# Two blocks on two token tiles: where the second block of tile 0 begins among the expert rows of tile 1, and the hand-over of the residual by halves

## The edit

The step at which `ahead` begins goes from 140 to 133, with `WIDER`, the row from which the ninth slot is used, from 150 to 143; `AHEAD`, the 2.35 steps for each row, stays. `finish(0)` goes from step 136 to 131. `finish` adds the four quarters of the residual in another order, so that the first 512 columns of all tokens are complete after two of the four additions. In `turn_x` TensorE waits for each half of the residual by itself, and in `project` the first four of the eight matmul steps of the first chunk wait only for the first half of the transposed input, the last four for the second. This holds for all layers of both tiles. The residual's own halves come from `total` in the first layer and from the additions of `project_out` in the second.

```diff
--- before.py
+++ after.py
@@ -1289,7 +1289,7 @@
 class Peer:
 
 
-    NI, RD, FEW, WIDER = QT * PH, 3, 37, 150
+    NI, RD, FEW, WIDER = QT * PH, 3, 37, 143
 
     def __init__(self, t, room, rows, slots):
         NI = self.NI
@@ -1433,7 +1433,7 @@
     def finish(self, T):
         t = self.t
         t.dve.wait_ge(*self.spent.at((T + 1) * PH * TOPK))
-        for r, c in QUARTERS:
+        for r, c in ((0, 0), (1, 0), (0, 1), (1, 1)):
             x = t.X[HALF * r:HALF * (r + 1), T, c * 512:(c + 1) * 512]
             t.dve.tensor_tensor(x, t.PS[2 * T + r][HALF * c:HALF * (c + 1), :], x,
                                 ALU.add).then_inc(*self.total.add())
@@ -1454,7 +1454,7 @@
                 self.share(it + 1)
             if n in self.choices:
                 self.choose(*self.choices[n])
-            if n == PH * TOPK + 8:
+            if n == PH * TOPK + 3:
                 self.finish(0)
             yield
         self.finish(1)
@@ -1610,8 +1610,8 @@
     banks = (L.pa, L.po)
 
     def pe():
-        t.pe.wait_ge(*L.done["x"])
         for h, free in ((0, L.free.get(0)), (1, L.po_free)):
+            t.pe.wait_ge(*L.done["x", h])
             if free is not None:
                 t.pe.wait_ge(*free)
             for k in range(4):
@@ -1642,6 +1642,7 @@
             t.dve.tensor_tensor(L.xt[:, 4 * h:4 * h + 4, :], banks[h][:, :].rearrange("p (k m) -> p k m", k=4),
                                 bc(t.col(gain)[:, 4 * h:4 * h + 4], P), ALU.mult).then_inc(*placed.add())
         L.free[0], L.po_free, L.done["xt"] = placed.at(1), placed.at(2), placed.at(2)
+        L.done["xt", 0] = placed.at(1)
         yield
 
     return led(L, pe(), act(), dve())
@@ -1793,6 +1794,7 @@
         t.dve.tensor_copy(L.xt[:, 0:4, :], banks[0][:, :].rearrange("p (k m) -> p k m", k=4)).then_inc(*placed.add())
         yield
         L.done["xt"] = placed.at(2)
+        del L.done["xt", 0]
         yield
 
     def act():
@@ -1831,13 +1833,16 @@
             while not t.w.ready(T, matrix, c):
                 yield
             i = t.w.take(T, matrix, c, n)
+            halves = j == 0 and ("xt", 0) in L.done
             if j == 0:
-                t.pe.wait_ge(*L.done["xt"])
+                t.pe.wait_ge(*L.done["xt", 0] if halves else L.done["xt"])
             t.w.wait(t.pe, i)
             pa, free = banks[j % nb], emptied[j - nb] if j >= nb else before.get(j % nb)
             if free is not None:
                 t.pe.wait_ge(*free)
             for k in range(KT):
+                if k == KT // 2 and halves:
+                    t.pe.wait_ge(*L.done["xt"])
                 ins = t.pe.matmul(pa[:, 0:n], L.xt[:, k, :], t.w.at(i, k, 0, n), start=k == 0, stop=k == KT - 1)
                 if k == KT - 1:
                     ins.then_inc(*summed.add())
@@ -2779,7 +2784,8 @@
     ev = Even(t, near, far)
     od = Odd(t, near, far, ev)
     for L, at in zip(lanes, (len(QUARTERS), QT * len(QUARTERS))):
-        L.done["x"] = peer.total.at(at)
+        L.done["x"] = L.done["x", 1] = peer.total.at(at)
+        L.done["x", 0] = peer.total.at(at - 2)
     lanes[1].other = lanes[0]
     ahead = second_block(lanes[0], (lambda: lambdas(t, ev), lambda: even_layer(lanes[0], ev, EVEN_PACE[0]),
                                     lambda: odd_layer(lanes[0], od, ODD_PACE[0])), out)
@@ -2791,7 +2797,7 @@
             t.pool.wait_ge(*t.attn_ready[1])
             peer.gathers(peer.FEW, peer.WIDER)
             peer.whole = True
-        if n == 140:
+        if n == 133:
             assert 1 in t.scores_ready
             for engine in (t.pe, t.dve, t.act, t.sp, t.pool):
                 engine.wait_ge(*t.scores_ready[1])
@@ -2802,7 +2808,7 @@
             t.sp.dma_start(t.count[0][:, :], dram["count"][:, P:]).then_inc(t.bias_in, 16)
             for a, m in ((od.cbias[0][:, :, :], "cbias0"), (od.pe_in[:, :, :], "phi_pe"), (od.w2[:, :, :], "phi_w2")):
                 t.sp.dma_start(a, dram[m]).then_inc(t.bias_in, 16)
-        if n > 140:
+        if n > 133:
             owed += AHEAD
             while owed >= 1.0:
                 owed -= 1.0
```

## The program it belongs to

```python
def first_block(x, ...):
    ...
        h = h + mixed @ w_out[l]
        h = h + peer_ffn(rms_norm(h, norm2_g[l]), ...)     # meta tokens are cut off behind it

def peer_ffn(h, w_query, sub_keys, peer_u, peer_v):
    ...     # idx: 8 heads x 16 experts for each token, g: their softmax
        u_sel = peer_u[idx]
        act = gelu(einsum('chkd,cd->chk', u_sel, hc)) * g
        v_sel = peer_v[idx]
        return einsum('chk,chkd->cd', act, v_sel)

def even_layer(x, ln, w_in, ...):                          # odd_layer has the same outer form
    h = rmsnorm(x, ln)
    ... = split_cols(h @ w_in, EVEN_SPLITS)
    ...     # two causal attentions over the tokens so far
    mixed = concatenate([oa * silu(az), ob * silu(bz)])
    return x + mixed @ w_out

def second_block(x, ...):
    x = even_layer(x, ...)
    x = odd_layer(x, ...)
    return x
```

## Baseline

| what | value |
|---|---|
| median of 3 runs | 1145.33 us (1145.16 to 1158.63) |
| profiled execution | 1147.96 us, span 1146.1 us |
| PE busy | 939.9 us (82%) |
| DVE busy | 732.8 us (64%) |
| ACT busy | 513.5 us (45%) |
| POOL busy | 306.2 us (27%) |
| mean granted clock of TensorE | 0.898 of full speed |
| HBM read over the span | 389.19 MB, 341 GB/s |

### One profiled run, no edit

The page is one execution under the profiler, slowest core; times in us unless marked ns, Lnnn a source line. Parts: engine busy times, 40 slices in busy tenths (PEclk is TensorE's granted clock), DMA queues, the critical chain, the costliest instruction groups (busy, mean ns, idle before and its releaser), DMA issues.

```text
span 1146.1 us, 14097 instructions
## 1 busy us (share of the span) xinstructions
PE 939.9 (82%) x4718; PEld 411.5 (36%) x4718; DVE 732.8 (64%) x2001; ACT 513.5 (45%) x1393; POOL 306.2 (27%) x298
## 2 busy tenths in 40 slices
PE   4998896777676879765798959897967899999998
PEld 4764431222222223221233423222433234554564
DVE  5866777789999686457656665755667742342354
ACT  5342245553443554334556654555676622322232
POOL 0000234425344444234242223332324510000000
PEclk9898998778877889877899978999987799999999
DMA  8043899999999999999999998999999987637630
GB/s 307 27 184 110 345 348 423 345 417 418 420 394 393 421 421 419 430 420 418 400 425 426 424 424 323 426 419 422 425 424 351 419 315 299 236 142 293 232 148 19
DMA packets 51881, 391.17 MB, mean 341 GB/s; under 512 B 5808, under 2 KB 10544, under 8 KB 11616
## 3 DMA queue, kind: packets, MB, share of 16 engines
q0 software_dynamic: 37536, 270.91, 57.7%
q1 hardware_dynamic: 13696, 118.63, 25.9%
q10 hardware_dynamic: 576, 0.72, 0.2%
HBM read 389.19 MB, written 1.05 MB: 341 GB/s over the span
## 4 chain that ended last, share of the span: by engine, by line
PE 37%; DVE 17%; DMA 14%; ACT 8%; issue 2%; POOL 0%; DVEq 0%; ACTq 0%
PE bank L1841 16%; DMA expert_rows<-in_peer_uv,peer_idx 14%; PE bank L1501 9%; DVE expert_rows L1449 7%; PE bank L2114 2%; ACT L1571 2%; PE bank L1197 2%; PE bank L2073 1%; PE bank L1712 1%; PE bank L1748 1%; ACT L1482 1%; ACT b_s L2198 1%; PE bank L2089 1%; ACT peer_diag L1487 1%; DVE r L1011 1%
## 5 line engine op out<-in xcount | busy, mean ns | idle before, releaser
L1517 POOL DMA_INDIRECT expert_rows<-in_peer_uv,peer_idx x256 | 293.0, 1144 | 519.3 <-PE bank L1501 470.1
L1501 PE MATMUL bank<-expert_rows,peer_diag 64*64 64x512 f32 x2048 | 321.3, 712 | 124.4 <-ACT peer_diag L1487 123.5
L1449 DVE CUSTOM_DVE_ANT_0 expert_rows<-expert_rows,HN 128x1024 f32<-128x1024 f32 x256 | 309.4, 1221 | 101.2 <-DMA expert_rows<-in_peer_uv,peer_idx 99.7
L1841 PE MATMUL bank<-w_ring,b_xt 128*128 128x512 f32 (+1 forms) x576 | 276.0, 606 | 3.4 <-DVE b_xt L1642 3.4
L1482 ACT ACTIVATE peer_dots<-peer_dots 128x1 f32<-128x1 f32 x256 | 51.5, 201 | 314.9 <-DVE peer_dots L1449 314.4
L1501 PEld LDWEIGHTS bank<-expert_rows,peer_diag 64*64 64x64 f32 x2048 | 61.3, 146 | 294.4 <-ACT peer_diag L1487 223.1
L1841 PEld LDWEIGHTS bank<-w_ring,b_xt 128*128 128x128 f32 x576 | 100.5, 193 | 135.0 <-issue 127.4
L1487 ACT ACTIVATE peer_diag<-peer_eyes,peer_dots 128x64 f32<-128x64 f32 x256 | 89.0, 348 | 11.7 <-PE bank L1501 3.4
L1483 ACT ACTIVATE peer_dots<-peer_dots,peer_ex 128x1 f32<-128x1 f32 x256 | 75.4, 295 | 8.3
L1571 ACT ACT_TABLE_LOAD x50 | 64.2, 1283 | 23.1 <-PE bank L1119 7.4
L1197 PE MATMUL bank<-w_ring,xt 128*128 128x512 f32 (+1 forms) x160 | 64.2, 548 | 5.3 <-DMA w_ring<-in_w_query 5.2
(11 more groups left out here) (407 smaller groups left out, 1144.1 us busy)
## 6 DMA issues: line engine op xcount, KB each, us to landing
w_ring<-in_w_in_e SPq DMA_DIRECT2D x16, 2048.0 KB, 10.6
w_ring<-in_w_in_o SPq DMA_DIRECT2D x14, 2048.0 KB, 10.0
w_ring<-in_w_query SPq DMA_DIRECT2D x6, 2048.0 KB, 8.1
w_ring<-in_w_out_e SPq DMA_DIRECT2D x4, 2048.0 KB, 10.0
w_ring<-in_w_out_o SPq DMA_DIRECT2D x4, 2048.0 KB, 11.7
w_ring<-in_w_in SPq DMA_DIRECT2D x2, 2048.0 KB, 15.1
w_ring<-in_w_out SPq DMA_DIRECT2D x2, 2048.0 KB, 7.9
expert_rows<-in_peer_uv,peer_idx POOLq DMA_INDIRECT x256, 11.7
```

Of the source, the lines that this page charges most:

```text
L1449: t.dve.tensor_tensor_reduce(u, u, t.HN[:, it // PH, :], 1.0, 0.0, ALU.mult, ALU.add, self.dots[:, it, k:k + 1]).then_inc(*self.dotted.add())
L1501: ins = t.pe.matmul(t.PS[2 * T + r][HALF * c:HALF * (c + 1), :], self.diag[tokens, n % self.RD, :], self.slot(n)[tokens, D + c * 512:D + ( ...
L1517: t.pool.indirect_dma_start(self.slot(n), None, t.dram["peer_uv"], bass.IndirectOffsetOnAxis(ap=self.idx[:, it, k:k + 1], axis=0)).then_in ...
L1841: ins = t.pe.matmul(pa[:, 0:n], L.xt[:, k, :], t.w.at(i, k, 0, n), start=k == 0, stop=k == KT - 1)
```

## A guess before measuring

Transfers bound the row loop up to 917 us, then tile 0's last projection on TensorE; 7 us less at the last sum and about 3 from the halves, 2 to 3 back for the clock: 1145.3 - 7.3 = 1138 us, range 1131 to 1146.

## On the chip

About level: a run takes 0.34% less time than it did.

The changed kernel takes 1144.22 us (median of 20 runs, 1137.85 to 1148.77) against 1147.31 us (20 runs, 1142.61 to 1158.63): ratio 0.9966, interval 0.9950 to 0.9981. By the ratio that is 0.34% or about 3.9 us less (the two medians differ by 3.1 us), where 7.3 us less had been forecast. The profiled executions have spans of 1142.5 and 1146.1 us.

The account below looks back on a forecast made before the run.

Parts of the forecast that it names:

- the transfers bound the row loop: Row loop up to 917 us: transfers at share 1.01 and 422 GB/s, bytes unchanged, so the earlier start saves nothing there.
- the lower clock of TensorE: Tile 1's first matmuls: the last rows no longer keep TensorE filled, so a lower clock may cost 2 to 3 us.
- The sign: Whole kernel: faster, 1138 us from 1145.3; chance 0.95 for within 2%, 0.03 for faster by over 2%.
- the 7 us at the last sum: End of row loop: projection moved about seven rows up, last row through at about 925, sum at about 929 instead of 936.05.
- the DMA share of 0.80 from 917 to 941 us: Last rows: read, with PE busy 22.82 of 24 us, as tile 0's last projection standing between them on TensorE.
- The rival that the prediction named: Rows before 917 us: new waits on PE and VectorE idle transfers some 10 us, 1149 us; no separate chance given.
- The halves: Two hand-overs, to tile 1 and before its second layer: additions and placings saved, together about 3 us.
- the hand-over to tile 1: Before tile 1's block: the halves save two additions of 0.68 us and one placing of 0.65 us.
- the forecast of 1.3 us: Before tile 1's second layer: the halves save one addition and one placing again.

## Review

### Why the prediction was wrong

The prediction said: up to 917 us the transfers bound the row loop and the change saves nothing there; behind 917 us tile 0's last projection on TensorE is in the way, and once it is moved up the last expert row lands at 925 us and its sum stands at 929 us, 7 us earlier; the halves save 3 us at two hand-overs; the lower clock of TensorE costs 2 to 3 us; 7.3 us in all. The sign was right, the size was 0.64% against a measured 0.34% (interval 0.19 to 0.50). The gain that was measured comes from the halves: alone they took the kernel from 1147.30 to 1144.11 us (ratio 0.9973, interval 0.9953 to 0.9994), the earlier start alone did not (1147.91 us).

**The step that failed is the 7 us at the last sum.** The prediction took the landing of the last rows as fixed by the trace of before (a load that waits for row 254 was issued at 923.13 us) and counted only what stood behind it. It read the DMA share of 0.80 from 917 to 941 us as a sign that TensorE and not the transfers held the last rows. By windows of the trace of before, the transfers were full while the rows landed, and the low share came behind them, from 936 us on (0.24):

```profile
917.00:923.00 6.00, 6.00 (x32) 1.69 (x25) 3.71 (x8) 3.38 (x12) 0.00 (x0) 1.00 1.00 419
```

With the earlier start alone the kernel took 1147.91 us against 1147.30, ratio 1.0012 with an interval of 0.9993 to 1.0032: no gain from the start is seen, and more than 0.07% is excluded. In the traces the last sum began at 934.03 us with the whole change and at 936.56 us with the earlier start alone, against 936.05 before.

In the trace of before, the dot of the last row began at 930.02 us and the sum 6.0 us behind it:

```profile
930.02 1.22 DVE L1449 CUSTOM_DVE_ANT_0 expert_rows<-expert_rows,HN 128x1024 f32<-128x1024 f32 x1
```

The prediction had this dot at 925 us. In the changed kernel it began at 930.65 us, no earlier than before, and the sum 3.4 us behind it (934.03): only the way from the dot to the sum became shorter, by 2.6 us. Of the 5.65 us by which the dot missed the forecast, 2.1 are the later landing of row 254 (925.27 us for 923.13). At one row each 2.5 us the last row then landed at about 927.8 us (an estimate), and the remaining 2.9 us it waited on VectorE, behind four other dots and an addition that had waited 6.47 us for tile 0's projection.

**Where the 7 us went.** The transfers set the landing of the last rows: up to the last row they run full. When VectorE was freed of tile 0's additions, it took the last rows exactly as they landed, one each 2.5 to 2.7 us, the last at 930.20 us, and the time did not change (ratio 0.9965, interval 0.9944 to 0.9985, against 0.9966 with the change as it is). When 12 of the 16 matmuls of tile 0's last projection were left out, the last gather was issued 6.9 us earlier, row 254 landed within 0.6 us of where it did, and the ratio was 0.9963 (interval 0.9945 to 0.9981). So moving the projection out of the way bought nothing that the transfers did not give. The two runs would not have told a gain of 2 us from none, so how the missing time divides between the landing and the wait on VectorE stays open. The Trainium skill says, in DMA: Bandwidth & Descriptors, section "Issuing engines are not separate DMA queues", that transfers started from different engines run on the same 16 DMA engines and interleave. The traces agree: from 700 to 780 us, where GpSimd's gathers and SyncE's weights are both under way, the two kernels move 420 and 424 GB/s; from 900 to 917 us, with gathers alone, 422 and 424, each time at a share of 1.01.

**Why the rows land later than before: not settled.** The bytes ahead of row 254 are the same, so a stretch in which the transfers run dry can show again at the end. Windows of the kernel before, and then of the changed one (the last two figures are DMA share and GB/s):

```profile
520.00:920.00 400.00, 330.07 (x1615) 120.24 (x1608) 259.30 (x694) 232.21 (x599) 134.48 (x118) 0.89 0.99 409
660.00:700.00 40.00, 23.50 (x115) 9.58 (x112) 29.57 (x69) 22.35 (x56) 12.43 (x11) 0.70 0.87 355
830.00:890.00 60.00, 43.68 (x304) 20.91 (x307) 40.82 (x114) 41.13 (x106) 20.59 (x17) 0.82 0.96 389
```

```profile
520.00:920.00 400.00, 337.32 (x1614) 123.78 (x1614) 257.28 (x692) 230.99 (x594) 132.97 (x119) 0.90 0.99 407
660.00:700.00 40.00, 32.88 (x140) 11.94 (x144) 26.71 (x63) 14.09 (x41) 12.41 (x12) 0.83 0.88 346
830.00:890.00 60.00, 42.60 (x304) 18.56 (x296) 43.65 (x121) 36.03 (x103) 24.73 (x20) 0.80 0.92 367
```

From 520 to 920 us the changed kernel moves 2 GB/s less, or 0.8 MB, which at 422 GB/s is 1.9 us; row 254 lands 2.1 us later (925.27 against 923.13). With the earlier start alone the rate was 405 GB/s, 1.6 MB or 3.8 us less, and row 254 landed 4.8 us later. The two traces with the block begun at step 140 have 409 GB/s both and row 254 at 921.4 and 923.1 us; the four with it begun at step 133, and the choice of experts left in place, have 404 to 408 and row 254 at 924.7 to 928.0. But with the block begun at step 128 the rate was 407 GB/s and row 254 landed at 922.2 us, earlier than in the trace of before, so the reckoning does not hold in every execution. The largest difference between the two traces above lies from 830 to 890 us, where gathers wait for slots: the loop stands while VectorE waits for the gate of tile 0's attention (b_gate, which ScalarE computes) and then works through the choice of the next head's experts. GpSimd, which issues the gathers, shows the stops. The timeline of before and then of the changed kernel:

```profile
863.88 1.68 POOL L1517 DMA_INDIRECT expert_rows<-in_peer_uv,peer_idx  x1 [12.60 <-PE bank L1501]
```

```profile
845.85 1.67 POOL L1517 DMA_INDIRECT expert_rows<-in_peer_uv,peer_idx  x1 [8.63 <-PE bank L1501]
...
871.33 0.94 POOL L1517 DMA_INDIRECT expert_rows<-in_peer_uv,peer_idx  x1 [4.51 <-PE bank L1501]
```

Before, the gate (VectorE waits 5.65 us for it) and the choice (854.6 to 857.8 us) follow each other in one stop of 12.6 us; in the changed kernel the gate's stop of 8.6 us comes alone, and stops of 3.7 and 4.5 us follow behind the choice (858.7 to 862.2 us). When the choice was moved up with the block, the rate from 830 to 890 us was 383 GB/s, but from 660 to 700 us it was 319, and row 254 landed at 925.7 us. With the choice left in place and the later projection cut short, one execution had 382 GB/s from 830 to 890 us too. So that the place of the choice makes the hole is not shown, nor that the hole explains the later landing; single executions differ by some microseconds there. The rival that the prediction named, transfers idle for some 10 us ahead of 917 us and a time of 1149 us, did not come in that size: row 254 landed 2.1 us later, and the earlier start alone took 1147.91 us against 1147.30.

**The halves: the direction was right, the hand-over to tile 1 was over-sized.** The prediction counted two additions and a placing there, 2 us. With the halves alone the way from the additions to tile 1's first projection shrank from 5.75 to 5.24 us, so only part of the placing was saved, because TensorE waits for all four additions and for tile 0's own last one before tile 1's block is begun. That wait stands in the code beside the change and was overlooked. Between the two layers of tile 1 the forecast of 1.3 us was met: 2.81 us became 1.46. The halves alone measured 0.9973 (interval 0.9953 to 0.9994), which is the gain of the whole change within its interval. The halves are the main cause of the measured gain: by traces 1.9 us, by the runs 3.1 us (0.7 to 5.4). The 3 us of the prediction lie within that interval; the traces show 1.9 of them.

**The clock: right in kind and about right in size.** Before, TensorE was busy through the last rows and had a granted clock of 1.00, 2.4 GHz, at the hand-over. In the changed kernel it was busy 3.79 of the 6 us (6.00 before) from 930 to 936 us, and the granted clock was 0.66 from 936 to 941 us. The windows of before and then of the changed kernel:

```profile
930.00:936.00 6.00, 6.00 (x26) 1.75 (x24) 1.25 (x4) 1.69 (x6) 0.00 (x0) 1.00 0.88 351
936.00:941.00 5.00, 3.82 (x14) 1.83 (x14) 3.99 (x6) 1.99 (x3) 0.95 (x3) 1.00 0.24 38
```

```profile
930.00:936.00 6.00, 3.79 (x32) 0.62 (x24) 3.78 (x7) 2.19 (x8) 0.00 (x0) 1.00 1.02 426
936.00:941.00 5.00, 3.97 (x11) 2.43 (x12) 2.23 (x4) 3.23 (x7) 2.65 (x5) 0.66 0.88 341
```

Before, the first 48 matmuls of tile 1 took 20.87 us:

```profile
941.80 20.87 PE bank L1841 x48
```

In the changed kernel they took 21.70 us, and the eight transposes ahead of them 1.80 us instead of 1.06: together 1.6 us, a little under the 2 to 3 forecast. With the earlier start alone the 48 matmuls took 23.25 us, 2.4 us more, with a clock of 0.68 from 941 to 950 us. So the idle time that an earlier start opens on TensorE is paid for at the next stage. The Trainium skill, TensorE: Matmul & The Clock Gate, section "What's actually happening", puts it so: "the default state is throttled, and activity releases the throttle." The rows above agree: the lower level (1.2 GHz for part of the stretch, 0.66 on average) came behind a stretch in which TensorE was busy 3.79 of 6 us, and not behind one in which it was busy all 6.

The sum of the two traces: 2.0 us at the last sum, 0.95 at the hand-over (the slower transposes already taken off), 1.35 between the layers, less 0.8 for the slower matmuls, 3.5 of the 3.6 us between the two spans. The 2.0 us at the last sum is within what single executions differ by, and the run with the earlier start alone did not show it; with the halves alone, the start as before, the last sum began at 934.39 us.

### What to carry to other kernels

Where a loop is bound by transfers, moving other work out of its last steps is worth only the time between the landing of the last data and the end of what is done with it; read that time from the landing itself. A mean DMA share over a window that reaches beyond the last landing says nothing of the rows in it: cut the window there. Look also at where the moved work's own waits come to stand: here the addition that waits for the projection stood ahead of the last five dots. Before a hand-over by parts is counted, look for a wait for the whole ahead of it on the same engine. Time freed on TensorE just ahead of a dense stage is partly taken back by its clock.

### What the runs showed of the hardware

Leaving out 24 of the 32 matmul instructions of the projection did not change when the rows landed, although their gathers were issued up to 6.9 us earlier: row 254 landed at 924.73 us for 925.27. The time from issue to landing grew instead: the last gather, issued at 911.10 us, landed 16.1 us later. The same 48 matmuls took 20.84 to 23.25 us behind hand-overs that differed in how busy TensorE had been: the granted clock from 941 to 950 us was 1.00 for the shortest and 0.68 for the longest.
